# From the first FFN to the mixer: squares per residual pair, scalings between the residuals, wide projection units first on four banks

## The edit

- The squares of a group are taken pair by pair, each as soon as its two residuals are done, where they waited for all eight.
- The norm sum of a group is placed after chunk 2 of the next group's products on TensorE, where it stood after chunk 5. That of the last group stands behind the first projection unit, where it stood ahead of it.
- The scaling and the modulation of groups 0 and 1 are cut in two halves each and placed behind the residuals of chunks 3, 4, 5 and 6 of the next group, where they stood whole behind chunk 7. Those of group 2 stay behind the last residual.
- The 16 "o" units come as four wide, four narrow, four wide, four narrow, where wide and narrow alternated. The first four use banks 0, 1, 3 and 4 and wait each for the residual that empties its bank, where the first two waited for `res` 48; the rest use banks 0 and 1 as before.

```diff
--- before.py
+++ after.py
@@ -439,7 +439,7 @@
 
 def mixer_order():
     F = lambda us: [("F",) + u for u in us]
-    o = [("F", "o", c, g) for c in range(8) for g in range(2)]
+    o = [("F", "o", c, g) for b in range(2) for g in range(2) for c in range(4 * b, 4 * b + 4)]
     out = o[:8] + [("GPX",), ("GPO",)] + o[8:] + F(of_head(0, "qkv")) + F(of_head(1, "qk")) + [("GTX",), ("GTO",)]
 
     out += weave([("D", u, 0, d) for u in range(2) for d in range(2)], F(of_head(0, "x")))
@@ -1002,9 +1002,8 @@
                     if ADA_AT[b] == 21:
                         pe_ada_turn(k, b)
 
-            if hf == 1 and g > 0 and oc == 5:
+            if hf == 1 and g > 0 and oc == 2:
                 pe_norm(k, 3 + g - 1, 512)
-    pe_norm(k, 5, 512)
 
 
 def pe_ffn2(k):
@@ -1078,14 +1077,15 @@
 def pe_fill(k, u):
     T, S, E = k.T, k.S, k.nc.tensor
     n = FILLS.index(u)
-    ps = T.ps[n % 2]
-    if n >= 2:
-        e, c = FILL_AT[FILLS[n - 2]]
+    ps = fill_bank(T, n)
+    if n >= 4:
+        e, c = FILL_AT[FILLS[n - 4 if n < 6 else n - 2]]
         E.wait_ge(S.pa if e == "A" else S.pv, c)
     else:
 
-        E.wait_ge(S.res, 48)
-        E.wait_ge(S.hh, 4 + n)
+        E.wait_ge(S.res, (43, 44, 46, 47)[n])
+    if n in (0, 4):
+        E.wait_ge(S.hh, 4 + n // 4)
     slot, val = RING[("ml", block_of(u))]
     wv = kcview(T.ring[slot], 512)
     E.wait_ge(S.wr[slot], val)
@@ -1111,9 +1111,15 @@
     inst.then_inc(S.pj, 1)
 
 
+def fill_bank(T, n):
+
+    return T.ps[(0, 1, 3, 4)[n] if n < 4 else n % 2]
+
+
 def pe_gates_others(k):
 
     T, S, E = k.T, k.S, k.nc.tensor
+    E.wait_ge(S.res, 48)
     E.wait_ge(S.hh, 6)
     E.wait_ge(S.g_wg, 16)
     pst = T.pst[0][:].bitcast(F32)
@@ -1159,6 +1165,8 @@
     for t in ORDER:
         kind = t[0]
         if kind == "F":
+            if t[1:] == FILLS[1]:
+                pe_norm(k, 5, 512)
             pe_fill(k, t[1:])
         elif kind == "GPX":
             pe_gates_others(k)
@@ -1454,10 +1462,12 @@
 
 
 
-def act_norm_squares(k, j, g, own, res=None):
+def act_norm_squares(k, j, g, own, res=None, parts=range(4), x1=None):
 
     T, S, A = k.T, k.S, k.nc.scalar
-    for i in range(4):
+    for i in parts:
+        if x1 is not None:
+            A.wait_ge(S.res, x1 + 2 * (i + 1))
         sqv = T.sqb[i][:].rearrange("p (c n) -> p c n", c=2)
         if j:
             A.wait_ge(S.nss, 4 * (j - 1) + i + 1)
@@ -1758,8 +1768,7 @@
     act_norm_in(k, 1)
     act_ffn1(k)
     for g in range(3):
-        A.wait_ge(S.res, 24 + 8 * (g + 1))
-        act_norm_squares(k, 3 + g, g, False)
+        act_norm_squares(k, 3 + g, g, False, x1=24 + 8 * g)
         act_norm_root(k, 3 + g, 512)
     act_mixer(k)
 
@@ -1771,24 +1780,27 @@
 
 
 
-def dve_norm_scale(k, j, g, own):
+def dve_norm_scale(k, j, g, own, halves=(0, 1)):
 
     T, S, V = k.T, k.S, k.nc.vector
     V.wait_ge(S.nrt, j + 1)
+    a, b = 4 * halves[0], 4 * halves[-1] + 4
     for x, o, n in xpieces(T, g, own):
-        inst = V.tensor_tensor(T.hh[:, g, :, o:o + n], x[:], T.rstd[j % 2][:, o:o + n].unsqueeze(1).to_broadcast([128, KC, n]), ALU.mult)
-    inst.then_inc(S.nrx, 1)
-
-
-def dve_norm_mod(k, j, g, n, ni):
+        inst = V.tensor_tensor(T.hh[:, g, a:b, o:o + n], x[:, a:b, :], T.rstd[j % 2][:, o:o + n].unsqueeze(1).to_broadcast([128, b - a, n]), ALU.mult)
+    if halves[-1] == 1:
+        inst.then_inc(S.nrx, 1)
+
+
+def dve_norm_mod(k, j, g, n, ni, halves=(0, 1)):
 
     T, S, V = k.T, k.S, k.nc.vector
     V.wait_ge(S.nrx, j + 1)
     w = WHICH[g]
-    for kc in range(KC):
+    for kc in range(4 * halves[0], 4 * halves[-1] + 4):
         inst = V.tensor_scalar(T.hh[:, g, kc, 0:n], T.hh[:, g, kc, 0:n], T.modA[:, ni, kc, w:w + 1], T.modB[:, ni, kc, w:w + 1],
                                ALU.mult, ALU.add)
-    inst.then_inc(S.hh, 1)
+    if halves[-1] == 1:
+        inst.then_inc(S.hh, 1)
 
 
 def dve_norm_half(k, i):
@@ -1883,9 +1895,10 @@
             oc, g = (n // 3, n % 3) if hf == 0 else (n % 8, n // 8)
             dve_residual(k, out, out % 6, oc, g, False, 0)
             out += 1
-            if hf == 1 and g > 0 and oc == 7:
-                dve_norm_scale(k, 3 + g - 1, g - 1, False)
-                dve_norm_mod(k, 3 + g - 1, g - 1, 512, 1)
+            if hf == 1 and g > 0 and oc in (3, 4):
+                dve_norm_scale(k, 3 + g - 1, g - 1, False, (oc - 3,))
+            if hf == 1 and g > 0 and oc in (5, 6):
+                dve_norm_mod(k, 3 + g - 1, g - 1, 512, 1, (oc - 5,))
     dve_norm_scale(k, 5, 2, False)
     dve_norm_mod(k, 5, 2, 512, 1)
 
```

## The program it belongs to

```python
def rmsnorm(x, g):
    xf = x.astype(jnp.float32)
    y = xf * lax.rsqrt(jnp.mean(xf * xf, axis=-1, keepdims=True) + EPS)
    return (y * g.astype(jnp.float32)).astype(x.dtype)

def layer(x, mods, l, p, ctx):
    m = [mods[:, j][:, None, :] for j in range(N_MOD)]
    g = p['g_norm'][l]
    hh = rmsnorm(x, g[0]) * (1 + m[1]) + m[0]
    x = x + 0.5 * m[2] * swiglu(hh, p['ffn1_w1'][l], p['ffn1_w3'][l], p['ffn1_w2'][l])
    hh = rmsnorm(x, g[1]) * (1 + m[4]) + m[3]
    y, ctx_out = token_mixer(hh, p, l, ctx)     # begins with h @ p['w_in'][l]
    x = x + m[5] * y
    ...
```

## Baseline

| | us |
|---|---|
| median of 3 runs (lowest, highest) | 1186.9 (1183.94, 1188.93) |
| the profiled execution's own time | 1185.11 |
| its span, the slowest core (core 5) | 1183.7 |
| spans of the other cores | 1173.5 to 1181.9 |
| TensorE busy (share of the span) | 1059.1 (89%) |
| VectorE busy | 458.4 (39%) |
| ScalarE busy | 385.7 (33%) |
| TensorE's share of the chain that ended last | 75% |

### Profiler output for the unedited kernel

How to read it: one execution, slowest core, us unless ns; L and a number is a source line. 1 busy time by engine, 2 the same in 40 slices (tenths; PEclk the granted TensorE clock), 3 DMA queues, 4 the chain that set the end, 5 groups by cost and what they waited for, 6 DMA issues and landing times.

```text
span 1183.7 us, 19664 instructions; the slowest of 8 cores (1173.5 to 1183.7 us)
## 1 busy us (share of the span) xinstructions
PE 1059.1 (89%) x6830; PEld 590.1 (50%) x6830; DVE 458.4 (39%) x991; ACT 385.7 (33%) x832; POOL 89.0 (8%) x167
## 2 busy tenths in 40 slices
PE   1299899999999989899998688888869999999998
PEld 0144344444444435555665445555534458565655
DVE  0361112322212376634455465655553236322211
ACT  2242120012121244435444466666663123311100
POOL 3000000000000001011001111111001000000000
PEclk9599899999999999999999899999968999999999
DMA  9999668342944302423143371100077606988011
GB/s 167 233 156 167 111 104 146 52 76 44 159 68 87 67 18 41 68 54 81 55 99 72 92 125 34 40 11 28 10 121 120 125 1 105 162 151 162 11 54 54
DMA packets 31313, 104.43 MB, mean 88 GB/s; under 512 B 7988, under 2 KB 17332, under 8 KB 22900
## 3 DMA queue, kind: packets, MB, share of 16 engines
q0 software_dynamic: 16784, 81.60, 41.3%
q1 hardware_dynamic: 14436, 21.59, 5.6%
HBM read 173.22 MB, written 11.55 MB: 156 GB/s over the span
## 4 chain that ended last, share of the span: by engine, by line
PE 75%; DMA 9%; ACT 6%; issue 4%; DVE 4%; POOL 1%; ACTq 0%; another core or an unknown queue 0%; DVEq 0%; POOLq 0%
PE ps L911 13%; PE ps L992 10%; PE ps L1031 8%; PE ps L1110 8%; PE ps L1412 7%; PE ps L1099 5%; PE ps L1051 5%; DMA arena<-w_ada 4%; DMA wring<-f1w 4%; PE ps L1094 4%; PE ps L891 4%; PE ps L1348 3%; ACT arena L1714 3%; PE ps L1322 2%; PE ps L1426 2%
## 5 line engine op out<-in xcount | busy, mean ns | idle before, releaser
L911 PE MATMUL ps<-hh,wring 128*128 128x512 bf16 x864 | 192.0, 383 | 0.0
L1843 DVE TENSOR_TENSOR arena<-arena,ps 128x512 bf16<-128x512 f32 (+1 forms) x110 | 69.5, 634 | 274.2 <-PE ps L911 171.4
L1504 ACT ACTIVATE arena<-ps 128x512 f32<-128x512 f32 (+1 forms) x110 | 60.9, 554 | 307.4 <-PE ps L911 197.0
L1110 PE MATMUL ps<-hh,wring 128*128 128x512 bf16 (+1 forms) x704 | 137.0, 343 | 7.0 <-DVE arena L2013 2.2
L911 PEld LDWEIGHTS ps<-hh,wring 128*128 128x128 bf16 x864 | 84.1, 99 | 105.7 <-issue 9.3
L1031 PE MATMUL ps<-hh,wring 128*128 128x512 bf16 (+1 forms) x704 | 115.0, 326 | 1.2 <-DVE arena L1843 0.9
L992 PE MATMUL ps<-arena 128*128 128x512 bf16 x528 | 114.8, 379 | 0.0
L1110 PEld LDWEIGHTS ps<-hh,wring 128*128 128x128 bf16 x704 | 65.4, 98 | 64.0 <-issue 16.4
L1031 PEld LDWEIGHTS ps<-hh,wring 128*128 128x128 bf16 x704 | 68.7, 98 | 46.9 <-issue 2.1
L992 PEld LDWEIGHTS ps<-arena 128*128 128x128 bf16 x528 | 51.6, 98 | 62.0 <-issue 0.4
L1099 PE MATMUL ps<-wring,hh 128*128 128x256 bf16 x576 | 73.9, 286 | 0.2 <-issue 0.2
(11 more groups left out here) (244 smaller groups left out, 1265.6 us busy)
## 6 DMA issues: line engine op xcount, KB each, us to landing
arena<-w_ada POOLq DMA_DIRECT2D x18, 1024.0 KB, 19.0
wring<-w_ml POOLq DMA_DIRECT2D x14, 1024.0 KB, 9.1
wring<-f2w POOLq DMA_DIRECT2D x8, 1024.0 KB, 16.6
wring<-f1w POOLq DMA_DIRECT2D x6, 1024.0 KB, 15.6
arena<-w_mg POOLq DMA_DIRECT2D x6, 1024.0 KB, 25.9
arena<-f1w POOLq DMA_DIRECT2D x8, 704.0 KB, 48.3
arena<-f2w POOLq DMA_DIRECT2D x4, 1408.0 KB, 20.4
nC<-stage SPq DMA_DIRECT2D x16, 256.0 KB, 2.2
```

The costliest lines, as they stand in the source:

```text
L911: inst = E.matmul(ps[:, 0:n], wv[:, kc, j * 128:(j + 1) * 128], T.hh[:, g, kc, 0:n], start=(kc == 0), stop=(kc == KC - 1))
L1110: inst = E.matmul(ps[:, 0:w], wv[:, kc, c0:c0 + 128], hv(T, kc, t0, w), start=(kc == 0), stop=(kc == KC - 1))
L1843: V.tensor_tensor(dst, T.sil[idx % 2][:, 0:n], T.ps[2 * (idx % 3) + 1][:, 0:n], ALU.mult).then_inc(S.mul, 1)
```

## Expected

TensorE bounds the kernel; group 2's tokens set the gate products at 437.9 + 1.7 + 4.4 + 2.7 + 0.3 = 447.0 instead of 452.36, gaining 5.4 us. 1186.9 less 5.3 gives 1181.6 us, range 1177.5 to 1185.6.

## On the chip

Run time stayed within half a per cent, down by 0.38%.

| | before | after |
|---|---|---|
| median of 11 runs each, us | 1185.7 | 1180.9 |
| ratio of after to before (95% interval) | | 0.9962 (0.995 to 0.9973) |
| slowest span in the profiled execution, us | 1183.7 (core 5) | 1181.8 (core 3) |
| TensorE's share of the chain that ended last | 75% | 72% |

What follows compares the result with a forecast made beforehand.

Steps and rivals of the forecast that it cites:

- the boundary: From the first FFN's last product to the gate products: these start at 447.0 instead of 452.36, a gain of 5.4 us.
- the forecast's two last steps: Behind the gate products: the second projection half's 1.5 us is lost at TensorE's wait; everything later moves by 5.4 us.
- The size of the old pause: Between the first FFN's last product and the gate products: 17.9 us, with 12.1 of TensorE work and 5.8 idle.
- PE already waits 2.63 us for ScalarE's gate chain at 501.68, and that chain begins with the gate products: At TensorE's wait at 501.68: another 1.5 us from the second projection half is lost; the wait's chain moves by 5.4 only.
- Everything behind shifts by that: All stages after that wait: they move by the 5.4 us gain; a little lost on the slowest core leaves 5.3.
- The rival that was named, late residuals from the halves: In first FFN products: halves, 7 us of VectorE in 9.5, hold back residuals and banks beyond the gain; 1189 us.

## Looking back

### Why the prediction was right about the boundary and missed what followed

The time forecast was 1181.6 us and the measured median is 1180.9, the gain by the ratio 4.5 us (3.2 to 5.9) against 5.3. The main cause is what was forecast: between the last product of the first FFN and the gate products most of TensorE's idle time went away, and that distance fell from 18.55 to 12.58 us (means of eight cores). But the pause was sized too small, the forecast's two last steps were wrong, and misses of opposite sign, more gained than forecast up to the gates and about 3 us lost far behind them, cancelled in part. That the time came so close is in part luck.

**The boundary, right to a tenth.** The forecast put the gate products at 447.0, 12.6 us after the last product; measured 12.58 on all cores. Its bound, the chain of norm sum, root, 4.4 us of scaling and 2.7 of modulation for group 2 (the last 512 tokens), is what the rows show: TensorE waits 0.43 us for it. With TensorE's new order alone the distance was 15.4 us, with the early squares and scalings alone also 15.4, with both 12.6, and 18.6 before, so each side is worth about half and neither carries the gain. With the whole change and only the scaling and modulation put back whole the distance was 15.4, with only the squares waiting for all residuals again 15.0.

**The size of the old pause, too small.** The forecast took 17.9 us from the slowest core. The mean of the eight was 18.55, since behind the old pause six cores had the clock at 1.2 GHz for a while (granted clock 0.50 in a window of core 0), which core 5, the one read, had not. The gain at the gates was 6.0 us, not 5.4.

**"PE already waits 2.63 us for ScalarE's gate chain at 501.68, and that chain begins with the gate products": wrong.** This step had TensorE's wait ahead of the second group of small transposes for the gates (the second turn) grow by the 1.5 us that the second eight projection units save. It is 2.63 or 2.64 us before and after on every core. It belongs to ScalarE's six small operations on the first group, which TensorE itself starts just ahead, so it travels with TensorE. What took most of the 1.5 us is a new wait of 0.90 to 0.96 us for VectorE, which evicts the next units behind its gate chain; 0.45 us came through. With seven instructions fewer on VectorE the wait is 0.49 to 0.58 us and 0.8 us came through: in the whole change one of VectorE's pauses, told below, lies in the middle of that chain.

**"Everything behind shifts by that": the step that failed.** The forecast allowed 0.1 us for losses there. In stages whose code the change leaves alone about 3 us were given back: 2.1 us between the second turn and the second FFN, 0.9 after the last product. The cause is the number of instructions on VectorE, 2234 instead of 2227 with waits counted, from splitting the scaling and modulation. The kernel before with seven repeats of a wait that is met already took 0.31% longer (0.16 to 0.45%, 3.7 us), with the boundary hardly changed (18.28 us against 18.55). The whole change with seven such waits dropped was 0.54% faster than before (0.33 to 0.75%, 6.4 us). In the profiles the merge, the mixer's last stage, takes 108.35 us with 2234 instructions and 108.0 with 2227, and the time after the last product 4.4 to 4.6 against 3.6, whatever else the kernel has. This is also why the early squares and scalings alone saved 3.2 us at the boundary and nothing at the end (ratio 1.0003).

The loss in the long middle stretch, from the second turn to the second FFN, is in part the clock's. There the granted clock stood at 1.2 GHz for 44.9 us before and 49.6 after the change, 49.2 with the seven waits alone and 46.4 with seven dropped (means of eight cores). Across the 64 cores of the eight profiles one more us of it goes with 0.35 us of time, which would be 1.6 us for 4.7. But it is not the clock alone: with the squares put back, and so with 2234 instructions, the low clock lasted 44.8 us, as before, and the stretch was still 1.3 us longer. Longer waits for VectorE lie ahead of low-clock stretches, but no run took the one away and kept the other, so how the change's own 2.1 us divide stays open.

**The rival that was named, late residuals from the halves, came in only a small part:** the forecast had VectorE some 1 us late from the halves put between the residuals. The last residual starts 0.38 us behind the end of the last product instead of 0.11, and no bank or norm sum waits for it.

### What to carry to other kernels

Sum the gain of a moved wait at the place, and then look at the stages whose code did not change: compare their lengths core by core, since a loss there is not the mechanism that one has in mind. When a split adds instructions to VectorE, put the number back by dropping waits that an earlier wait of the same engine has met already, and measure both counts before the split is judged. A pause read on one core can be the mildest of eight: read it on all.

### What the runs showed of the hardware

VectorE pauses about 0.40 us at fixed places of its instruction stream. Counted in the traces, gaps of 0.39 to 0.42 us stand ahead of instructions 187, 571, 699, 1083, 1211, 1467, 1851 and 1979 on all cores with 2234 instructions, each 59 above a multiple of 128. With 2227 they stand ahead of 571, 1083, 1211 and 2107, and of 187 or, in the change with seven waits dropped, 315. Gaps of the same length that belong to the work move by seven with it (621 to 628, 1528 to 1535); these do not: the places stay, and other instructions lie on them. Not every such place shows one: at some a wait or a running operation can hide it (0.79 us of idle time stand ahead of 1851 with 2227), but ahead of 59 and of 1339 with 2234 stand 0.04 us, and no run shows why. A pause costs time only where it meets work that others wait for, so seven cheap instructions hundreds of us earlier decide about it. In the rows it costs 0.35 us at the start of the merge. The last store (128 KB) took 2.7 to 3.3 us on the cores of the four kernels with 2234 instructions, where a packet of the instruction queue starts 0.6 to 1.2 us behind its issue, and 2.0 to 2.3 us on those of the four with 2227, where none starts until 4.2 us behind it. The next place of the series would be 2235, just behind the last of 2234 instructions.

That the pauses are the engine's instruction fetch is inferred from their spacing and from the packets of the instruction queue: in the kernels before and after, behind 16 of the 17 places on every core a packet of 8192 bytes starts within 6.5 us. No run shows the fetch itself holding VectorE. The Trainium skill, "Runtime: NRT & Kernel Launch", section "Instruction fetch mechanics", says that each engine streams its instructions by a DMA queue of its own in blocks of 256 and that crossing a block is mostly hidden. Here the nearest places lie 128 apart (571 and 699, 1083 and 1211), and each of the gaps counted above took 0.40 us of VectorE; the measurement decides.
